# A mixture-of-experts block: adding each pair's results to the hidden state by place-token products

## The edit

The result rows no longer go through DRAM. For each block, VectorE builds a 128x512 matrix, from places of the block to tokens, that holds a token's weight where the place holds that token and zero elsewhere. TensorE multiplies it with the block's scaled result, in eight products (four tiles of 128 tokens by two halves of the width), each written to the same PSUM bank, and VectorE adds each to `h` before the next. The eight products of a pair are spread over the work of the next pair but one: three in the gate product, three in the up product, one behind the turned tokens, one in the down product. Those of the pair last but one stand together ahead of the last down product; those of the last pair follow the end and use eight banks. The weight of each place is made once by products of the place and block tables with the routing weights, which are split into three bf16 parts. The last down weights come in two halves of their columns. The store of the rows, their table of places, the read back and the additions at the end are taken out. The loop for further blocks adds its results in the same manner.

```diff
@@ -1662,11 +1659,13 @@
 
 
         h = alloc(top, "h", [P, NT, D])
-        wts = alloc(top, "wts", [P, NT, 2])
+        wts = alloc(top, "wts", [P, 2, NT])
+        tok_at, w_at = (alloc(top, n, [P, NBLK]) for n in ("tok_at", "w_at"))
+        ovw = alloc(top, "ovw", [P, 2])
+        toks = alloc(top, "toks", [P, NT])
         slots = alloc(top, "slots", [P, NBLK], I32)
         over = alloc(top, "over", [1, 16], I32)
-        idx = alloc(top, "idx", [P, 2], I32)
-        y_at = alloc(top, "y_at", [P, NBLK], I32)
+        idx = alloc(top, "idx", [P, 1], I32)
         gf = mod[:, 0, :]
         eps = alloc(top, "eps", [P, 1])
         fss, frt = (alloc(top, f"f{n}", [P, NT]) for n in ("ss", "rt"))
...
+        w_blk = rb("w_blk", [P, 2 * NT, NBLK])
+        w_part = rb("w_part", [P, 3, 2 * NT, NBLK], BF16)
...
-                    eng.wait_ge(r_ent, 1)
+                    eng.wait_ge(r_wt, 1)
                     eng.wait_ge(r_ov, 1)
...
+        def matrix(b):
+
+            return mat[:, :].rearrange("p (i t) -> p i t", i=NT)
...
+        bank_of = (0, 4, 6, 2)
+
+        def two_banks(i):
+            return ps[:, bank_of[i]:bank_of[i] + 2, :].rearrange("p b n -> p (b n)")
...
@@ -1846,8 +1857,14 @@
                 for b in range(2, NPAIR):
                     for kind in "gud":
                         load_expert(sp, kind, b - (kind == "d"))
-                load_expert(sp, "d", NPAIR - 1)
-
+                for c in range(2):
+                    for half in range(2):
+                        s_, turns = place_of("d", NPAIR - 1, half)
+                        if c == 0:
+                            sp.wait_ge(unit_free[s_], turns + fills[s_])
+                        sp.dma_start(expert_slot(s_, 4)[:, :, 512 * c:512 * c + 512],
+                                     dn[2 * NPAIR - 2 + half][:, :, 512 * c:512 * c + 512])\
+                            .then_inc((unit_in[s_], d_rest[half])[c], 16)
                 def first():
...
-                def last():
-                    sp.wait_ge(v_st, 16 * OVER)
-
-                for q_ in range(2):
-                    sp.wait_ge(y_st[q_], 16 * (NPAIR // 2))
-                further(sp, first, body, last)
-                for i in range(NT):
-                    for j in range(2):
-                        sp.dma_start(ya[2 * i + j], y_rows[i, j]).then_inc(f_in[2 * i + j], 16)
...
-                def store(b):
-                    pool.wait_ge(e_y, 2 * b + 2)
-                    pool.indirect_dma_start(y_dram, bass.IndirectOffsetOnAxis(ap=y_at[:, b:b + 1], axis=0), yo[:, b % 2, :],
-                                            None, bounds_check=2 * T - 1, oob_is_err=False)\
-                        .then_inc(y_st[b % 2], 16)
-
                 pool.wait_ge(r_sl, 1)
                 pool.wait_ge(x_clear, 1)
                 gather(0)
                 gather(1)
-                pool.wait_ge(r_ya, 1)
-                for b in range(NPAIR):
-                    if b + 2 < NPAIR:
-                        gather(b + 2)
-                    store(b)
-                for q_ in range(2):
-                    pool.wait_ge(y_st[q_], 16 * (NPAIR // 2))
+                for b in range(2, NPAIR):
+                    gather(b)
...
+                link(TT(w_blk[:, :, :], oh_blk[:, :, :], wts[:, :, :].rearrange("p j i -> p (j i)").unsqueeze(2)
+                        .to_broadcast([P, 2 * NT, NBLK]), ALU.mult))
+                for m in range(2):
+                    link(dve.tensor_copy(w_part[:, m, :, :], w_blk[:, :, :]))
+                    link(TT(w_blk[:, :, :], w_blk[:, :, :], w_part[:, m, :, :], ALU.subtract))
+                dve.tensor_copy(w_part[:, 2, :, :], w_blk[:, :, :]).then_inc(r_wp, 1)
+
                 def tokens(b):
                     dve.wait_ge(e_xT, b + 1)
...
 
-                def finish(b):
-                    for c in range(2):
+                def finish(b, *one):
+                    for c in one or range(2):
                         dve.wait_ge(e_d, 2 * b + c + 1)
-                        if c == 0:
-                            wait(dve, y_st[b % 2], 16 * (b // 2))
+                        if c:
+                            expert_done(dve, "d", b)
                         else:
-                            expert_done(dve, "d", b)
+                            wait(dve, e_c, 8 * (b - 1))
                         dve.tensor_tensor(yo[:, b % 2, 512 * c:512 * c + 512], ps[:, 2 + c, :],
                                           mod[:, 5, 512 * c:512 * c + 512], ALU.mult).then_inc(e_y, 1)
 
+                e_link = Chain(dve, e_dve)
+
...
+
+                    dve.wait_ge(e_wat, 1)
+                    wait(dve, e_c, 8 * b)
+                    e_link(dve.scalar_tensor_tensor(toks[:, :], C("tile_down")[:, 0:NT], float(P),
+                                                    tok_at[:, b:b + 1].to_broadcast([P, NT]), ALU.mult, ALU.add))
+                    e_link(TT(matrix(b), C("iota").unsqueeze(1).to_broadcast([P, NT, P]),
+                              toks[:, :].unsqueeze(2).to_broadcast([P, NT, P]), ALU.is_equal))
+                    e_link(TS(matrix(b), matrix(b), w_at[:, b:b + 1], None, ALU.mult))
+                    dve.sem_inc(e_mat, 1)
+
                 tokens(0)
+                dve.wait_ge(r_wt, 1)
+                dve.tensor_copy(w_at[:, :], ps[:, 3, 2 * NBLK:3 * NBLK]).then_inc(e_wat, 1)
                 gated(0)
                 tokens(1)
+
+                def added(b, n):
+
+                    if b >= 0:
+                        dve.wait_ge(e_c, 8 * b + n + 1)
+                        part = h[:, n // 2, 512 * (n % 2):512 * (n % 2) + 512]
+                        dve.tensor_tensor(part, part, ps[:, 7, :], ALU.add).then_inc(e_h, 1)
+
                 for b in range(1, NPAIR):
+                    for n in range(5):
+                        added(b - 2, n)
                     gated(b)
+                    added(b - 2, 5)
                     if b + 1 < NPAIR:
                         tokens(b + 1)
+                    for n in (6, 7):
+                        added(b - 2, n)
+                    places(b - 1)
                     finish(b - 1)
+                for n in range(8):
+                    added(NPAIR - 2, n)
+                places(NPAIR - 1)
+                f_link = Chain(dve, f_dve)
                 finish(NPAIR - 1)
 
                 def first():
-                    for q_ in range(2):
-                        dve.wait_ge(y_st[q_], 16 * (NPAIR // 2))
+                    pass
...
+
+                def last():
+                    dve.wait_ge(v_c, NT * OVER)
+
+                further(dve, first, body, last)
+
                 dve.wait_ge(f_ld, 16)
 
-                def summed(i):
-                    dve.wait_ge(f_in[2 * i], 16)
-                    link(dve.scalar_tensor_tensor(h[:, i, :], ya[2 * i], wts[:, i, 0:1], h[:, i, :], ALU.mult, ALU.add))
-                    dve.wait_ge(f_in[2 * i + 1], 16)
-                    dve.scalar_tensor_tensor(h[:, i, :], ya[2 * i + 1], wts[:, i, 1:2], h[:, i, :], ALU.mult, ALU.add)\
-                        .then_inc(f_h, 1)
+                def whole(i):
+                    dve.wait_ge(f_c, i + 1)
+                    dve.wait_ge(e_h, 8 * (NPAIR - 1))
+                    dve.tensor_tensor(h[:, i, :], h[:, i, :], two_banks(i), ALU.add).then_inc(f_h, 1)
 
                 def normed(i):
                     dve.wait_ge(f_rt, i + 1)
-                    link(dve.reciprocal(frt[:, i:i + 1], frt[:, i:i + 1]))
+                    f_link(dve.reciprocal(frt[:, i:i + 1], frt[:, i:i + 1]))
                     dve.scalar_tensor_tensor(ya[2 * i], h[:, i, :], frt[:, i:i + 1], gf, ALU.mult, ALU.mult)\
                         .then_inc(f_o, 1)
 
-                summed(0)
+                whole(0)
                 for i in range(1, NT):
-                    summed(i)
+                    whole(i)
                     normed(i - 1)
                 normed(NT - 1)
...
                     ins.then_inc(e_xT, 1)
+
+                def spread(b, n):
+
+                    if b >= 0:
+                        pe.wait_ge(e_mat, b + 1)
+                        pe.wait_ge(e_y, 2 * b + 2)
+                        wait(pe, e_h, 8 * b + n)
+                        pe.matmul(ps[:, 7, :], matrix(b)[:, n // 2, :], yo[:, b % 2, 512 * (n % 2):512 * (n % 2) + 512],
+                                  start=True, stop=True).then_inc(e_c, 1)
 
...
                                             xgT[:, b % 2, k, HALF * r:HALF * r + HALF], w[r][:, k, :], start=(k == 0),
                                             stop=(k == KD - 1))
-                    ins.then_inc(e_g if kind == "g" else e_u, 1)
+                        if k == KD - 1:
+                            ins.then_inc(e_g if kind == "g" else e_u, 1)
+                        if k in (1, 4, 7):
+                            spread(b - 2, 3 * "gu".index(kind) + k // 3)
 
                 def hidden(b):
...
@@ -2383,13 +2432,24 @@
```

(135 more changed lines are left out.)

## The program it belongs to

```python
def hier_moe(u, w_rg, b_rg, w_re, b_re, w_gate, w_up, w_down):
    ...
    comb = grp_w * jax.nn.softmax(top_v, axis=-1)
    expert_id = grp * EXPERTS_PER_GROUP + top_i
    ...
    def expert_block(args):
        xblk, e = args
        hid = jax.nn.silu(xblk @ w_gate[e]) * (xblk @ w_up[e])
        return hid @ w_down[e]
    yb = lax.map(expert_block, (xb, blk_exp)).reshape(P, D)
    y = jax.ops.segment_sum(yb * buf_w[:, None], buf_tok, num_segments=N + 1)[:N]
    return y.reshape(B, T, D).astype(u.dtype)
...
        h = h + gt2 * hier_moe(u2, w_router_grp[l], b_router_grp[l], w_router_exp[l], b_router_exp[l],
                               moe_w_gate[l], moe_w_up[l], moe_w_down[l])
    return rmsnorm(h, norm_final_g)
```

## Baseline

| what | value |
|---|---|
| median of 3 runs (lowest, highest) | 1309.2 us (1309.09, 1310.15) |
| profiled execution | 1306.26 us, span 1304.4 us |
| TensorE (PE) busy | 1125.7 us, 86% |
| VectorE (DVE) busy | 388.4 us, 30% |
| mean granted TensorE clock | 0.918 |
| moved by DMA | 295.17 MB, mean 226 GB/s |

### Its profile

The page is one execution under the profiler, slowest core; times in us unless marked ns, Lnnn a source line. Parts: engine busy times, 40 slices in busy tenths (PEclk is TensorE's granted clock), DMA queues, the critical chain, the costliest instruction groups (busy, mean ns, idle before and its releaser), DMA issues. The chain is left out here.

```text
span 1304.4 us, 16842 instructions
## 1 busy us (share of the span) xinstructions
PE 1125.7 (86%) x7213; PEld 583.3 (45%) x7213; DVE 388.4 (30%) x644; ACT 219.2 (17%) x443; POOL 162.6 (12%) x211
## 2 busy tenths in 40 slices
PE   6999999999998897989899993988988878887771
PEld 5543344644555555979645451333323333333330
DVE  3244427233005444345522335111111101111105
ACT  4011213221003552424200120000000000000002
POOL 2100001050102443223100000010000000000000
PEclk7899999799996997989899995989989998888995
DMA  9512534325605000000082536999999999999975
GB/s 363 201 65 96 200 114 169 129 85 184 183 26 136 1 1 26 4 2 4 19 311 96 219 124 263 400 428 427 427 427 427 429 426 427 428 427 427 427 297 204
DMA packets 56757, 295.17 MB, mean 226 GB/s; under 512 B 8755, under 2 KB 15253, under 8 KB 43113
## 3 DMA queue, kind: packets, MB, share of 16 engines
q1 hardware_dynamic: 48362, 278.02, 53.3%
q0 software_dynamic: 6016, 11.87, 2.5%
q10 hardware_dynamic: 2304, 4.20, 0.8%
HBM read 284.61 MB, written 16.79 MB: 231 GB/s over the span
## 5 line engine op out<-in xcount | busy, mean ns | idle before, releaser
L2368 PE MATMUL ps<-ring,zrT 128*64 128x512 f32 x704 | 169.4, 638 | 33.3 <-issue 30.4
L894 PE MATMUL ps<-ring,uT 128*128 128x512 f32 x384 | 168.6, 596 | 0.6 <-PE ps L825 0.6
L2388 PE MATMUL ps<-ring,hdT 128*64 128x512 f32 x352 | 122.4, 632 | 6.0 <-issue 4.0
L2368 PEld LDWEIGHTS ps<-ring,zrT 128*64 128x64 f32 x704 | 58.1, 146 | 135.6 <-issue 135.1
L885 PE MATMUL ps<-uT,ring 128*128 128x512 f32 x256 | 115.1, 608 | 2.0 <-DVE uT L619 1.4
L894 PEld LDWEIGHTS ps<-ring,uT 128*128 128x128 f32 x384 | 72.1, 191 | 91.5 <-issue 91.5
L2171 DVE TENSOR_TENSOR zrT<-zrT,ps 128x512 f32<-128x512 f32 x16 | 11.0, 687 | 289.0 <-PE ps L2368 289.0
L2368 PE MATMUL ps<-mg,zrT 128*64 128x512 f32 x160 | 73.2, 612 | 7.4 <-issue 7.4
L885 PEld LDWEIGHTS ps<-uT,ring 128*128 128x128 f32 x256 | 49.0, 194 | 67.4 <-issue 66.4
L1977 ACT ACTIVATE zrT<-ps 128x512 f32<-128x512 f32 x16 | 9.6, 597 | 412.6 <-PE ps L2368 412.6
L1902 POOL DMA_INDIRECT y_dram<-zrT,y_at x16 | 16.3, 1017 | 437.1 <-DVE zrT L2180 437.1
(11 more groups left out here) (383 smaller groups left out, 1478.0 us busy)
## 6 DMA issues: line engine op xcount, KB each, us to landing
ring<-in_moe_w_gate_dram SPq DMA_DIRECT2D x22, 2048.0 KB, 30.0
ring<-in_moe_w_up_dram SPq DMA_DIRECT2D x22, 2048.0 KB, 33.6
ring<-in_moe_w_down_dram SPq DMA_DIRECT2D x22, 2048.0 KB, 32.7
ring<-in_w_in_dram SPq DMA_DIRECT2D x8, 2048.0 KB, 13.9
ring<-in_w_ada_dram SPq DMA_DIRECT2D x8, 2048.0 KB, 9.2
mod<-in_moe_w_up_dram SPq DMA_DIRECT2D x5, 2048.0 KB
mg<-in_moe_w_up_dram SPq DMA_DIRECT2D x5, 2048.0 KB, 30.8
uT<-in_moe_w_down_dram SPq DMA_DIRECT2D x5, 2048.0 KB, 36.0
```

Of the source, the lines that this page charges most:

```text
L894: ins = pe.matmul(ps[:, n % 4, :], uT[:, k, P * i:P * i + P], w, start=(k == 0), stop=(k == KD - 1))
L2368: ins = pe.matmul(ps[HALF * r:HALF * r + HALF, "gu".index(kind), :], xgT[:, b % 2, k, HALF * r:HALF * r + HALF], w[r][:, k, :], start=(k = ...
L2388: ins = pe.matmul(ps[HALF * r:HALF * r + HALF, 2 + c, :], hdT[:, j, HALF * r:HALF * r + HALF], w[r][:, j, 512 * c:512 * c + 512], start=(j ...
```

## Forecast, written ahead of the run

Before, the weight stream bounds the expert stage; after, TensorE at about 31.7 us a pair. The stage ends 28 us later, the end's 14 us chain less 10.7 and 3 us nets about zero to one: forecast 1334 us, range 1314 to 1350.

## Measured

Slower: a run takes 2.2% more time than it did.

The changed kernel takes 1339.9 us (median of 4, 1331.8 to 1342.0) against 1309.7 us before (median of 4, the three of above among them): 1.022 of it, 95% interval 1.0177 to 1.0262, so 30 us slower. The profiled execution took 1339.78 us with a span of 1338.0 us.

What follows compares the result with a forecast made beforehand.

Steps and rivals of the forecast that it cites:

- The pace: In the expert stage, TensorE sets about 31.7 us a pair: 30.2 us of products and turnings, 1.5 us of gaps and changes.
- The stage as a whole: Over 14 turns of the expert stage, the last but one down product ends at 1293 us, 28 us later than before.
- The bytes off the stream: In the expert stage, 4.2 MB of result rows leave the DMA stream of weights, some 9 us over the stage.
- The end: After the stage, added products ahead of the last down product against a shorter finish and less waiting: net about zero to one.
- chain: Ahead of the last down product, eight products sharing one bank alternate with additions of 0.69 us: about 8 x 1.75 = 14 us.
- shorter finish: After the last scaling, the last store, read back and four additions go, giving back 10.7 us of 28 us.
- 3 us of waiting: At the end, 3 us of waiting goes; the last down product starts from half its weights.
- The last weights by halves: At the end, the last down product starts from half its weights; 3 us of waiting goes.
- The way to the other side: Products and gaps overlap so well that the stream stays the limit in the stage: 1302 us; chance of faster 0.1.

## Looking back

### Why the prediction was right in its cause and direction, and where it was off

**The main cause.** The change turned a stage that waited for weights into one that waits for TensorE. It adds eight full float32 products of 128x128 by 128x512 to each pair, which filled the 20% of TensorE's time that had been free and more: it is busy 100.00 us of 100 where it was 80.33. With all but one column of these products left out for the first 14 pairs, and every wait kept, the kernel took 1305.7 us instead of 1339.9. With two of them per pair done twice it took 1365.5 us, 25.6 more, for 24.4 us of further products. So the stage follows TensorE's work one to one.

**The pace: right, at nearly the size.** The prediction added up 30.2 us of products and turnings and 1.5 us, estimated without a row, of gaps and changes of tile, 31.7 us a pair; 31.48 were measured. The parts were not as told. Five of the eight inserted products stand between 64-column ones and cost 1.21 us each, the two ahead of a turning some 1.1 us and the one behind the turned tokens 1.03 us: together 9.3 us, where the sum had 7.0 and the 1.5 us. There are hardly any gaps. Against that, the sum had full durations where the next group starts before they are over: 7.09 us for each of the gate, up and down products, which take 6.86 us from start to start (16 times 0.43), and 1.15 and 0.75 us for the turnings of tokens and hidden rows, which took 1.04 and 0.56. The Trainium skill, TensorEngine Tiling (Array Packing), section Key Properties, says that a change of the tiling mode drains TensorE. The extra 0.34 us of a product between 64-column ones agree with it, but no run here parts a drain from the load of wider weights. The page FP8 and Floating Point Precision of the Trainium skill, section TensorE Precision Notes, says that a true float32 product makes four passes: an estimate from it, four times 512 columns at 2.4 GHz, is 0.85 us, and the trace agrees with 0.87.

**The stage as a whole: oversized by 4 us.** The prediction had the last but one down product end 28 us later. The turning behind it came 24.3 us later. The 0.22 us a pair over 14 turns are 3 of the difference; the rest is rounding.

**The bytes off the stream: right for the kernel before, void for the changed one.** The prediction gave the 4.2 MB of result rows 9 us where the stream stays the limit and nothing otherwise. Leaving the stores of 14 pairs out of the kernel before, 3.7 MB, brought its last down product 8.4 us forward and the time to 1297.2 us. Putting a store of the same 4.2 MB into the changed kernel left it at 1338.1 against 1339.9 us.

**The end: the step that failed.** The prediction had the end change by zero to one, from a chain of 8 x 1.75 = 14 us, less 10.7 us of shorter finish and 3 us of waiting. From the turning of the last pair's hidden rows to the end it was 39.0 us before and 48.3 us after, 9.3 us more. The shorter finish was right: 10.3 us. The chain was the mis-sized term: 19.5 us from its first product to the last down product. A round of product and addition through one bank takes 1.97 us at full clock, as a product by itself takes 1.10 us and not 0.87; with the last addition outside the chain, that makes 7 x 1.97 + 1.0 = 14.8 us. But the granted clock fell to 0.50, which is 1.2 GHz, while TensorE alternated with VectorE: five products took 2.01 to 2.05 us instead of 1.10, and the down product behind them 8.8 us instead of 7.09, together some 6.4 us that the prediction didn't have. The rest is that 1.7 us of waiting went and not 3 (the kernel before waited 2.01 us there), and the 0.8 us of the chain. What the clock takes isn't fixed: where the products of the first 14 pairs formed one column only, the same eight full products at the end took 1.10 us seven times and 1.80 us once, and the chain 15.5 us. No run shows what decides when the clock falls. With the eight products spread over five banks they took 7.1 us, the clock stayed at 1.00 and the kernel took 1327.0 us, 12.9 less. So of the 30 us that the change costs, some 13 are those of the single bank and the clock that falls with it. The two misses, 4 us too much in the stage and 9 too little at the end, partly cancelled, which is luck. The forecast of 1334 us stood, besides, 3 to 4 us under the prediction's own sum, 1309.2 + 28 + 0 to 1 = 1337 to 1338 us, for which it had no term.

**The last weights by halves: no gain.** The prediction had 3 us of waiting go, as the last down product starts from half its weights. The kernel before waited 2.01 us for them, and the changed one doesn't, yet not by the halves: the DMA share is 0.00 from 1270 us on in the changed kernel, 40 us before the last down product starts. Weights that have long landed need no halves. A run with whole loads was not made.

**The way to the other side.** The prediction named 1302 us for a kernel whose products fit beside the stream; its terms make 1309.2 - 9 - 10.7 + 14 = 1303.5 us. With one column of each product of the first 14 pairs it took 1305.7 us. So even with products of little cost the change, with its one bank at the end, would have gained some 3 us only, in an interval that reaches to no gain: the last hidden rows came 6.8 us earlier than before, but from there to the end that kernel still took 43.4 us, against 39.0 before and 34.1 with five banks.

### What to carry to other kernels

Taking bytes off a full stream pays only as long as the engine that takes over their work has time to spare in the same turn: add up that engine's turn first, with a float32 product at its measured price and a surcharge for each change of tile shape. Work that is woven into a loop has a remainder behind it; there its products meet no other work to fill the waits, so they need several banks. And once the limit has moved, a gain elsewhere measures as nothing, as the 4.2 MB did here.

### What the runs showed of the hardware that was not expected

- A full float32 product set between 64-column products cost 1.21 us where one among its kind took 0.87, and with a single column it still cost 0.47 us.
- TensorE had run at full clock, and while it alternated 1.10 us of product with 0.87 us of waiting its granted clock fell to 0.50. It fell in the fourth product in three kernels whose TensorE had run almost without a break through the stage, and in the eighth in the kernel with one column of each product, whose TensorE had waited again and again. The same eight products without waits stayed at 1.00, as did the kernel before through its single wait of 2.01 us ahead of the last down product.
- While TensorE was the limit, the DMA engines showed a share of 1.00 at 417 GB/s: a nearly full DMA share did not mean that the stream was the limit. The time from issue to landing of a gate load, 13.0 us at the median instead of 30.0, told it; the second line is the changed kernel's. With the store put back the engines carried all of 427 GB/s and a gate load took 13.9 us; with one column of each product, where TensorE waited again, it took 30.9 us.

```profile
ring<-in_moe_w_gate_dram SPq DMA_DIRECT2D x22, 2048.0 KB, 30.0
ring<-in_moe_w_gate_dram SPq DMA_DIRECT2D x22, 2048.0 KB, 13.0
```
